# Semaphore waits carried by the instruction that needs them, in a two-mixer transformer block

**Trace summary.** The page is one execution under the profiler, slowest core; times in us unless marked ns, Lnnn a source line. Parts: engine busy times, 40 slices in busy tenths (PEclk is TensorE's granted clock), DMA queues, the critical chain, the costliest instruction groups (busy, mean ns, idle before and its releaser), DMA issues.

```text
span 2831.6 us, 59004 instructions; the slowest of 8 cores (2788.4 to 2831.6 us)
## 1 busy us (share of the span) xinstructions
PE 2635.5 (93%) x19360; PEld 1497.7 (53%) x19360; DVE 1496.1 (53%) x2898; ACT 1401.5 (49%) x2894; POOL 276.1 (10%) x358
## 2 busy tenths in 40 slices
PE   4888999898999999999998999999989999999998
PEld 2466666576544444444445676666654444444444
DVE  4786777677333743223246777776763365212212
ACT  4466767676522755125325777776763255111111
POOL 0010100202011011001001101011010100110100
PEclk9899999999799999999999999999989999999999
DMA  7101011502133599547423111105022438863632
GB/s 161 12 8 24 11 17 17 67 8 26 29 34 34 177 180 149 104 109 109 66 75 52 25 17 17 17 3 69 6 54 23 44 108 205 112 105 105 75 45 97
DMA packets 229002, 184.11 MB, mean 65 GB/s; under 512 B 107818, under 2 KB 198444, under 8 KB 228716
## 3 DMA queue, kind: packets, MB, share of 16 engines
q0 software_dynamic: 199712, 87.05, 26.3%
q1 hardware_dynamic: 29004, 93.29, 10.2%
HBM read 233.52 MB, written 33.55 MB: 94 GB/s over the span
## 4 chain that ended last, share of the span: by engine, by line
PE 81%; DVE 6%; DMA 6%; issue 4%; ACT 2%; SPq 0%; DVEq 0%; POOL 0%; ACTq 0%; POOLq 0%
PE ps L1034 21%; PE ps L1048 11%; PE ps L928 8%; PE ps L884 8%; PE ps L826 8%; PE ps L972 8%; PE ps L854 6%; PE ps L989 4%; PE ps L891 4%; DVE pmax L1301 3%; DMA qk<-mrow 2%; DMA wsl<-w_in 2%; DMA xin<-x 1%; DVE tst L1210 1%; PE ps L829 1%
## 5 line engine op out<-in xcount | busy, mean ns | idle before, releaser
L1301 DVE TENSOR_REDUCE pmax<-ps 128x1 f32<-128x512 f32 (+3 forms) x1280 | 730.4, 605 | 263.2 <-PE ps L928 142.0
L1138 ACT ACTIVATE pbf<-ps 128x512 bf16<-128x512 f32 (+1 forms) x1152 | 617.9, 575 | 309.3 <-PE ps L826 248.9
L1034 PE MATMUL ps<-reg,wgu 128*128 128x512 bf16 x2816 | 613.9, 380 | 2.9 <-DMA wgu<-w_up 2.9
L928 PE MATMUL ps<-qk,qk 80*128 80x512 bf16 (+3 forms) x1280 | 432.7, 356 | 57.2 <-DVE pmax L1301 17.0
L826 PE MATMUL ps<-qk,qk 82*128 82x256 bf16 (+1 forms) x2304 | 442.3, 277 | 43.7 <-DMA qk<-mrow 43.7
L1034 PEld LDWEIGHTS ps<-reg,wgu 128*128 128x128 bf16 x2816 | 274.9, 98 | 331.0 <-issue 5.6
L854 PE MATMUL ps<-vv,pbf 128*128 128x129 bf16 (+1 forms) x4352 | 381.8, 211 | 5.4 <-ACT pbf L1138 3.3
L854 PEld LDWEIGHTS ps<-vv,pbf 128*128 128x128 bf16 x4352 | 295.1, 100 | 116.4 <-issue 33.0
L1437 DVE TENSOR_TENSOR actT<-ps,sg 128x512 bf16<-128x512 f32 x176 | 121.7, 691 | 407.5 <-PE ps L1034 393.1
L884 PE MATMUL ps<-reg,wsl 128*128 128x512 bf16 x1024 | 297.3, 392 | 20.4 <-DMA wsl<-w_in 20.0
L1048 PE MATMUL ps<-Wd,actT 128*128 128x512 bf16 x1408 | 309.2, 379 | 4.6 <-DVE actT L1437 4.6
(11 more groups left out here) (114 smaller groups left out, 2562.0 us busy)
## 6 DMA issues: line engine op xcount, KB each, us to landing
xin<-x SPq DMA_DIRECT2D x51, 512.0 KB, 4.7
wgu<-w_gate POOLq DMA_DIRECT2D x44, 512.0 KB, 8.6
wgu<-w_up POOLq DMA_DIRECT2D x44, 512.0 KB, 10.8
x1s<-tst SPq DMA_DIRECT2D x32, 512.0 KB, 3.0
xin<-x1s SPq DMA_DIRECT2D x32, 512.0 KB, 4.0
y<-tst SPq DMA_DIRECT2D x32, 512.0 KB, 2.9
wsl<-w_in POOLq DMA_DIRECT2D x48, 256.0 KB, 6.5
Wd<-w_down POOLq DMA_DIRECT2D x22, 512.0 KB, 12.6
```

Source lines behind the costliest of these rows:

```text
L928: ins = e.matmul(ps[:, bank, 0:k1 - 512 * pc], lhsT=q[0:80, qt * 128:(qt + 1) * 128], rhs=kx[0:80, 512 * pc:k1], start=True, stop=not diag ...
L1034: ins = e.matmul(ps[:, b0 + up, :], lhsT=wg[:, kc, w0:w0 + 128], rhs=h2T[:, kc, cs], start=(kc == 0), stop=(kc == 7))
L1138: e.activation(out=PBF[us % NPB][:, 0:w], in_=ps[:, us % 3, 0:w], func=AF.Exp).then_inc(s_exp, 1)
L1301: e.tensor_reduce(out=pmax[a][:, qt, pc:pc + 1], in_=ps[:, bank, 0:nk], axis=AX.X, op=ALU.max).then_inc(s_edve, 1)
```

**Starting point.**

- time, median of 3 (range): 2831.42 us (2828.53 to 2846.45)
- profiled execution, time: 2833.44 us
- its span, slowest core (all cores): 2831.6 us (2788.4 to 2831.6)
- PE busy: 2635.5 us (93%), 19360 matmuls
- DVE busy: 1496.1 us (53%), 2898 instructions
- ACT busy: 1401.5 us (49%), 2894 instructions
- mean granted TensorE clock of that core: 0.972

**Task.**

```python
# x: (16, 2048, 1024) float32, one layer
h = rms_norm(x, norm_mix_pre_g)
mq, mk, mv, dq, dk, dv, ga, gb = split(h @ w_in)      # 8 MoBA heads, 4 differential heads of 64, two gates
ya = moba_attention(mq, mk, mv)      # causal; each query block of 256 sees its own block and its top 3 past blocks; ALiBi
yb = diff_attention(dq, dk, dv, lam) # causal; softmax(q1 k1) - lam * softmax(q2 k2), values of 128; ALiBi
yb = rms_norm(yb, diff_subln_g) * 0.8
merged = sigmoid(ga) * (ya @ w_branch_a) + sigmoid(gb) * (yb @ w_branch_b)
x = x + rms_norm(merged @ w_out, norm_mix_post_g)
h = rms_norm(x, norm_ffn_pre_g)
f = (silu(h @ w_gate) * (h @ w_up)) @ w_down          # inner width 2816
return x + rms_norm(f, norm_ffn_post_g)
```

**Change tried.** The wait that comes last before a compute instruction becomes a field of that instruction (`ins._wait_ge`); other waits ahead of the same instruction stay instructions of their own. This is done on PE, ACT, DVE and GpSimd. Where a matmul group has several instructions, the first one carries the wait. Some waits that an earlier wait of the same engine already implies are dropped as well: the bias-row, constant and projection waits of most guard tiles and gate passes, and `s_vv1` of most transposes of the maxima. In a few places the order of two waits is exchanged. No arithmetic, tile or order of work changes.

```diff
+    def rows_landed(what, seq, k):
+        if what == "n" and seq == 0:
+            return XFIRST[k], s_xf[k], 16
+        i = LOAD[(what, seq, k)]
+        return XIN[i % 3], s_x[i % 3], 16 * (i // 3 + 1)
+
     def rows_loaded(e, what, seq, k):
-        if what == "n" and seq == 0:
-            e.wait_ge(s_xf[k], 16)
-            return XFIRST[k]
-        i = LOAD[(what, seq, k)]
-        e.wait_ge(s_x[i % 3], 16 * (i // 3 + 1))
-        return XIN[i % 3]
+        rows, sem_, value = rows_landed(what, seq, k)
+        e.wait_ge(sem_, value)
+        return rows
...
+    def emptying(seq, key):
         n = PLAN[seq].table[key]
-        e.wait_ge(s_eact if n.eng == "act" else s_edve, BASE[seq][n.eng] + n.number)
+        return (s_eact if n.eng == "act" else s_edve), BASE[seq][n.eng] + n.number
...
         def norm_transposes(seq, k, bank):
             psb = ps[:, bank, :].bitcast(BF16)
-            e.wait_ge(s_hn, 16 * seq + k + 1)
             hn = HNF if seq == 0 else HN
             for kc in range(8):
                 ins = e.transpose(out=psb[:, kc * 128:(kc + 1) * 128], in_=hn[k % 2][:, kc * 128:(kc + 1) * 128],
                                   identity=ident[:])
+                if kc == 0:
+                    ins._wait_ge(s_hn, 16 * seq + k + 1)
...
-            if us >= 3:
-                e.wait_ge(s_exp, us - 2)
             for j, (col, q0, nq) in enumerate(u.parts):
                 kt = 2 * u.n + j
                 ins = e.matmul(ps[:, sb, col:col + nq], lhsT=kx[0:82, kt * 128:(kt + 1) * 128],
                                rhs=q[0:82, u.c * 256 + q0:u.c * 256 + q0 + nq], start=True, stop=not u.last)
+                if us >= 3 and j == 0:
+                    ins._wait_ge(s_exp, us - 2)
...
-            e.wait_ge(s_exp, us + 1)
             begun = not u.first
             for j, (col, q0, nq) in enumerate(u.parts):
                 for t in range(q0 // 128, 2):
...
                     ins = e.matmul(acc[:, t, 0:w], lhsT=pb[:, pc:pc + 128],
                                    rhs=VV[u.g % 2][:, 2 * u.n + j, v0:v0 + w], start=not begun,
                                    stop=u.last and j == t, skip_group_check=True)
+                    if j == 0 and t == 0:
+                        ins._wait_ge(s_exp, us + 1)
...
-            if opens(step):
-                if n.prev:
-                    emptied(e, seq, n.prev)
-                elif seq >= 1 and bank == 5:
-                    down_read(e, seq, 15)
-                elif seq >= 1:
-                    transposed(e, s_trc, seq, 8 + bank)
+            free = None
+            if opens(step) and n.prev:
+                free = emptying(seq, n.prev)
+            elif opens(step) and seq >= 1 and bank == 5:
+                down_read(e, seq, 15)
+            elif opens(step) and seq >= 1:
+                transposed(e, s_trc, seq, 8 + bank)
...
+                    if kc == 0 and free:
+                        ins._wait_ge(*free)
...
                 _, _, a, c = step
-                e.wait_ge(s_vv1, 12 * seq + 12)
-                e.wait_ge(s_ks, 8 * seq + 2 * (g // 2) + a + 1)
-                e.wait_ge(s_ac, 32 * (seq + 1))
-                e.wait_ge(s_qkx[p], 64 * (4 * seq + g // 2 + 1))
-                emptied(e, seq, ("q", g, c))
+                if g == 1 and a == 0 and c == 2:
+                    e.wait_ge(s_vv1, 12 * seq + 12)
+                    e.wait_ge(s_ac, 32 * (seq + 1))
+                if c == 2:
+                    e.wait_ge(s_ks, 8 * seq + 2 * (g // 2) + a + 1)
+                if a == 0 and c == 2:
+                    e.wait_ge(s_qkx[p], 64 * (4 * seq + g // 2 + 1))
+                if a == 0:
+                    emptied(e, seq, ("q", g, c))
                 ins = e.matmul(ps[0:72, bank, :], lhsT=diffw[a][:, :], rhs=QK[p][a][0:72, c * 512:(c + 1) * 512],
                                start=True, stop=True)
+                if free:
+                    ins._wait_ge(*free)
...
                 diagonal = pc == qt // 4
-                if pc == 0 and qt % 4 == 0:
+                if pc == 0 and qt == 0 and a == 0:
                     e.wait_ge(s_qkx[p], 64 * (4 * seq + g // 2 + 1))
-                    e.wait_ge(s_negtri, 16)
+                    if seq == 0 and g == 0:
+                        e.wait_ge(s_negtri, 16)
+                if pc == 0 and qt % 4 == 0 and a == 0:
                     emptied(e, seq, ("q", g, qt // 4))
                     emptied(e, seq, ("k", g, qt // 4))
-                    if not is_diff(g) and qt == 8:
-                        emptied(e, seq, ("gm", g, a, 3))
+                if pc == 0 and qt == 8 and not is_diff(g):
+                    emptied(e, seq, ("gm", g, a, 3))
                 ins = e.matmul(ps[:, bank, 0:k1 - 512 * pc], lhsT=q[0:80, qt * 128:(qt + 1) * 128],
                                rhs=kx[0:80, 512 * pc:k1], start=True, stop=not diagonal)
+                if free:
+                    ins._wait_ge(*free)
...
-                    pair_read(e, seq, used - 3)
                     cs = slice(half * 1024 + c2 * 512, half * 1024 + (c2 + 1) * 512)
                     for up in range(2):
                         w0 = 256 * up + 128 * fi
                         for kc in range(8):
                             ins = e.matmul(ps[:, b0 + up, :], lhsT=wg[:, kc, w0:w0 + 128], rhs=h2T[:, kc, cs],
                                            start=(kc == 0), stop=(kc == 7))
+                            if up == 0 and kc == 0:
+                                ins._wait_ge(*pair_reading(seq, used - 3))
...
-    def row_scale(e, src, k, ring, s_done):
+    def row_scale(e, src, k, ring, s_done, s_source, value):
 
         ss = ring[k % 4]
-        e.activation(out=junk[:], in_=src, func=AF.Square, accum_out=ss[:, 0:1]).then_inc(s_done, 1)
-        e.wait_ge(s_done, 3 * k + 1)
-        e.activation(out=ss[:, 1:2], in_=ss[:, 0:1], func=AF.Ln, scale=1.0 / D,
-                     bias=epsD[:, 0:1]).then_inc(s_done, 1)
-        e.wait_ge(s_done, 3 * k + 2)
-        e.activation(out=ss[:, 1:2], in_=ss[:, 1:2], func=AF.Exp, scale=-0.5).then_inc(s_done, 1)
+        ins = e.activation(out=junk[:], in_=src, func=AF.Square, accum_out=ss[:, 0:1])
+        ins._wait_ge(s_source, value)
+        ins.then_inc(s_done, 1)
+        ins = e.activation(out=ss[:, 1:2], in_=ss[:, 0:1], func=AF.Ln, scale=1.0 / D, bias=epsD[:, 0:1])
+        ins._wait_ge(s_done, 3 * k + 1)
...
-                    e.wait_ge(s_qk, us + 1)
-                    e.activation(out=PBF[us % NPB][:, 0:w], in_=ps[:, us % 3, 0:w], func=AF.Exp).then_inc(s_exp, 1)
+                    ins = e.activation(out=PBF[us % NPB][:, 0:w], in_=ps[:, us % 3, 0:w], func=AF.Exp)
+                    ins._wait_ge(s_qk, us + 1)
+                    ins.then_inc(s_exp, 1)
...
-                e.tensor_reduce(out=pmax[a][:, qt, pc:pc + 1], in_=ps[:, bank, 0:nk], axis=AX.X,
-                                op=ALU.max).then_inc(s_edve, 1)
+                ins = e.tensor_reduce(out=pmax[a][:, qt, pc:pc + 1], in_=ps[:, bank, 0:nk], axis=AX.X, op=ALU.max)
+                ins._wait_ge(*full)
+                ins.then_inc(s_edve, 1)
...
-            e.wait_ge(s_pv, seq * NU + CHUNK_END[ch])
             if ch % 16 == 0 and g in (3, 5, 7):
                 made(e, seq, ("yt", g - 2, 3))
-            e.reciprocal(out=r[:], in_=acc[:, :, lc]).then_inc(s_rl, 1)
-            e.wait_ge(s_rl, chs + 1)
+            ins = e.reciprocal(out=r[:], in_=acc[:, :, lc])
+            ins._wait_ge(s_pv, seq * NU + CHUNK_END[ch])
+            ins.then_inc(s_rl, 1)
             if not is_diff(g):
-                e.tensor_tensor(out=YG[g % 2][:, 2 * c:2 * c + 2, 64 * mp:64 * mp + 64],
-                                in0=acc[:, :, o0:o0 + 64], in1=r[:].unsqueeze(2).to_broadcast([128, 2, 64]),
-                                op=ALU.mult).then_inc(s_fin, 1)
+                ins = e.tensor_tensor(out=YG[g % 2][:, 2 * c:2 * c + 2, 64 * mp:64 * mp + 64],
+                                      in0=acc[:, :, o0:o0 + 64], in1=r[:].unsqueeze(2).to_broadcast([128, 2, 64]),
+                                      op=ALU.mult)
+                ins._wait_ge(s_rl, chs + 1)
+                ins.then_inc(s_fin, 1)
```

More of the change, by code:

```diff
@@ L747, in pair, with pair_reading, making @@
         return 2 * (n % 3)
-    def pair_read(e, seq, n):
+    def pair_reading(seq, n):
         if n < 16:
-            e.wait_ge(s_ot, 3 * (16 * seq + n) + 2)
-            return
+            return s_ot, 3 * (16 * seq + n) + 2
         half, r = divmod(n - 16, 52)
         if r < 44:
-            e.wait_ge(s_act, 44 * (2 * seq + half) + r + 1)
-        else:
-            e.wait_ge(s_pt, 3 * (16 * seq + 8 * half + r - 44) + 2)
+            return s_act, 44 * (2 * seq + half) + r + 1
+        return s_pt, 3 * (16 * seq + 8 * half + r - 44) + 2
     def emptied(e, seq, key):
+        e.wait_ge(*emptying(seq, key))
+    def emptying(seq, key):
         n = PLAN[seq].table[key]
```

(128 more changed lines are left out.)

153 lines of the change are left out of this document (75 added, 78 removed).

**After the run.** Run time went down by 3.3%.

The changed kernel takes 2739.2 us (median of 4, from 2737.4) where the kernel before took 2830.2 us in the same comparison: a ratio of 0.9672, with a 95% interval of 0.9626 to 0.9717. That is 3.3% or some 93 us faster, more than the low end of the predicted range allowed.

The account below looks back on a forecast made before the run. The prediction took PE to set the pace in attention, with 81% of the chain that ended last. It summed 2831 - 40 (PE) - 3 (ACT and DVE) to about 2788 us, range 2745 to 2838.

Parts of the forecast that it names:

- the change acts in attention alone: Whole kernel: almost all effect falls in attention; merge and FFN give nothing, a wait there standing before 16 matmuls of 512 columns.
- the number of wait instructions in TensorE's stream: Attention on PE: about 3,800 instructions removed, at most 30 ns each, recover 38 to 57 us of 113 us "issue"; 40 taken.
- ScalarE and VectorE bring only a few us: ACT and DVE: starts some tens of nanoseconds earlier, but only their 8% of the chain can shorten; 3 us taken.
- The way to a slower kernel: PE weight loads held by their wait: 0.09 us on one in ten of 3,600 pieces gives 2863 us; over 1% slower 0.06.

**Why the prediction was wrong.**

The prediction had the direction and the place right, and the size and the mechanism wrong: it expected 2788 us, within 2745 to 2838, and 2739 us was measured.

**That the change acts in attention alone: right.** The two attention phases gave 82 us (medians over the cores: 644.3 to 604.3 us, and 628.1 to 585.9 us), the merge and FFN phases 3 us and 1 us.

**That what counts is the number of wait instructions in TensorE's stream: wrong, and the step that failed.** The prediction took one instruction less for each score unit, weighted sum and guard tile, some 3,800 (4,939 went), at up to 30 ns each, and put 40 us on it. With 3,584 satisfied waits added to the changed kernel on TensorE, it took 2733 us, no more than without. With 9,544 satisfied waits added on all engines, it took 2737 us. So wait instructions that are already satisfied when their turn comes were hidden behind the work in flight. The size was off too: with TensorE's part of the change alone the kernel took 2775 us, 2.2% or some 62 us less, where the prediction had 40.

**The main cause is which wait is the blocked one.** Two variants of the changed kernel have at each place both a wait instruction and a wait in the field, one of them satisfied since the start, and exactly as many instructions, 58,397. They took 2737 us with the wait that matters in the field and 2787 us with it as an instruction of its own. A wait instruction that is blocked runs only after the signal has come, and what it guards starts behind it. The traces price that hop: 114 ns instead of 51 on TensorE, 105 instead of 35 on VectorE, 93 instead of 32 on ScalarE. By the ratios to the kernel before, 0.9835 against 0.9669, this is 1.7% of the time.

**The other half is order and number of the waits behind the blocked one; its mechanism is shown only in part.** The variant with every blocked wait an instruction of its own, but placed last and with the implied waits (those that an earlier wait of the same engine already covers) dropped, was already 1.7% faster than before (interval 0.8 to 2.5%). Dropping TensorE's 545 implied waits alone gave 1.1% (0.6 to 1.6%); the difference between the two is within the noise. In the kernel before the implied waits stood behind the wait for the bank. In a row of five at a clear place, TensorE's weight load started 0.54 us after the copy that freed it, and 0.06 us after it in the changed kernel. Putting the same 545 back ahead of the wait in the field cost nothing that was seen (2737 us). That the whole 1.1% comes from places like this is not shown. On the slowest core 24 of the 64 rows of five or six waits began with the blocked one, and with the implied waits dropped one to three are left on each core; rows of two that begin so are about as many as before. All waits behind a blocked one together took 40 us before and 30 us without the implied ones (medians over the cores). That is 10 of the 31 us. What the rest is, perhaps what such a delay sets off later in the schedule, stays open.

**That ScalarE and VectorE bring only a few us: wrong, and the largest miss in size.** The prediction priced them by their 8% of the chain that ended last, and by their being idle half of the time, and wrote 3 us. Its size of the single hop, some tens of nanoseconds, was right (61 to 70 were measured); what it had wrong is who waits behind it. With the change made on ScalarE, VectorE and GpSimd alone, and TensorE left as it was, the kernel took 2780 us, 2.1% or some 60 us less. The hops that became shorter lie inside the loop from a score through its exponential to the weighted sum, and from a guard tile through its row maximum to the next, and TensorE, which is busy 93% of the span, stands behind them. The chain follows TensorE's own instructions wherever they touch one another by their modelled ends. Short holes between the starts of matmuls are hidden there: TensorE's busy time fell from 2635.5 to 2593.7 us with the same 19,360 matmuls at nearly the same granted clock (0.972 and 0.974). Of the 96 us between the two profiled spans, 42 were inside what the page before counted as busy.

**The two parts do not add.** TensorE's part alone gave 2.2%, the others' alone 2.1%, both together 3.3%. No run shows why.

**The way to a slower kernel did not come.** The prediction's case for 2863 us was a weight load that is held by its own wait where it used to run under the matmul before it. Nothing of it was seen in the time; where TensorE really waited, the load starts 51 to 53 ns after the end of what released it.

**What to carry to other kernels.**

Put the wait that is satisfied last into the field of the instruction that needs it, and every other wait ahead of it: on all engines, those idle half of the time as well, if they are part of a tight loop between engines. In this kernel, wait instructions that are satisfied when they are reached were not worth hunting for, unless they stood behind one that blocks. When a stage consists of short pieces, do not read the price of a hop from the shares of the chain or from TensorE's busy time, but from the distance between the end of a releaser and the start of what it released.

**What the runs showed that was not expected.**

- Satisfied wait instructions on TensorE cost nothing one by one: with 3,584 of them added the ratio is 0.9651, and without them 0.9672, although each takes 51 ns in the trace.
- In a row they start 106 ns apart on TensorE (median), so five in a row of which the first is blocked put half a microsecond between the signal and the load.
- A wait in the field changes what the profile can name. The kernel before has 130.4 us of idle time before the weight loads of the guard tiles put down to "issue", and 33.0 us before those of the weighted sums:

```profile
PEld ps L928 <- issue: 130.4, 322, 3.9
...
PEld ps L854 <- issue: 33.0, 123, 0.7
```

The changed kernel names the releaser:

```profile
PEld ps L955 <- DVE pmax L1360: 45.5, 122, 1.9
...
PEld ps L862 <- ACT pbf L1179: 19.3, 69, 0.6
```

A large "issue" in front of short pieces can thus be a wait for another engine in disguise.
